# Weights times values of a stick-breaking mixer, computed transposed with two heads on the two halves of the array's columns

**Profile.** How to read it: one execution, slowest core, us unless ns; L and a number is a source line. 1 busy time by engine, 2 the same in 40 slices (tenths; PEclk the granted TensorE clock), 3 DMA queues, 4 the chain that set the end, 5 groups by cost and what they waited for, 6 DMA issues and landing times.

```text
span 2036.8 us, 26261 instructions
## 1 busy us (share of the span) xinstructions
PE 1991.7 (98%) x9408; PEld 1648.0 (81%) x9408; DVE 1166.4 (57%) x1636; ACT 1049.5 (52%) x1601; POOL 50.6 (2%) x106
## 2 busy tenths in 40 slices
PE   7999999999999999999999998999999999999998
PEld 5888778888888878788888887888888888778887
DVE  4555655555655585555565557565556556546554
ACT  5444545544544465644454446554455445535443
POOL 2000000000100000000000000000000000000000
PEclk9999999999999999999999999999999999999999
DMA  6555432655555553455555544255556555425553
GB/s 211 190 187 181 162 124 83 206 185 186 186 186 185 166 179 121 155 186 185 185 186 186 185 148 137 85 166 185 187 171 199 186 188 183 144 84 165 185 185 114
DMA packets 242712, 342.21 MB, mean 168 GB/s; under 512 B 11981, under 2 KB 194906, under 8 KB 242650
## 3 DMA queue, kind: packets, MB, share of 16 engines
q1 hardware_dynamic: 242272, 341.34, 51.8%
q10 hardware_dynamic: 378, 0.02, 0.0%
HBM read 340.27 MB, written 1.05 MB: 168 GB/s over the span
## 4 chain that ended last, share of the span: by engine, by line
PE 93%; DVE 3%; ACT 3%; DMA 1%; issue 0%; SPq 0%; POOLq 0%; POOL 0%; ACTq 0%; DVEq 0%
PE psum L424 83%; PE psum L572 2%; DVE wlo L411 2%; ACT whi L397 1%; PE psum L806 1%; PE psum L455 1%; PE psum L757 1%; PE psum L824 1%; PE psum L1413 1%; PE psum L707 0%; PE psum L761 0%; PE psum L768 0%; DMA raw<-in_ffn_wi 0%; PE psum L827 0%; PE psum L1387 0%
## 5 line engine op out<-in xcount | busy, mean ns | idle before, releaser
L411 DVE SCALAR_TENSOR_TENSOR wlo<-raw,gains,whi 128x512 fp32r<-128x512 f32 (+2 forms) x900 | 611.8, 743 | 357.5 <-ACT whi L397 357.4
L424 PE MATMUL psum<-whi,xT_hi 128*128 128x512 f32 (+1 forms) x1960 | 778.1, 397 | 20.7 <-DVE wlo L411 7.1
L424 PE MATMUL psum<-whi,xT_lo 128*128 128x512 f32 (+1 forms) x1960 | 763.9, 390 | 0.0
L424 PE MATMUL psum<-wlo,xT_hi 128*128 128x512 f32 (+1 forms) x1960 | 761.7, 389 | 0.0
L397 ACT ACTIVATE whi<-raw,gains 128x512 fp32r<-128x512 f32 (+2 forms) x900 | 570.1, 708 | 70.2 <-PE psum L424 64.5
L424 PEld LDWEIGHTS psum<-whi,xT_hi 128*128 128x128 f32 x1960 | 369.3, 188 | 95.2 <-DVE wlo L411 19.2
L424 PEld LDWEIGHTS psum<-whi,xT_lo 128*128 128x128 f32 x1960 | 368.8, 188 | 77.6
L424 PEld LDWEIGHTS psum<-wlo,xT_hi 128*128 128x128 f32 x1960 | 369.7, 189 | 70.8
L407 DVE TENSOR_TENSOR wlo<-raw,whi 128x2048 fp32r<-128x2048 f32 x100 | 229.2, 2292 | 139.2 <-ACT whi L393 139.2
L393 ACT ACTIVATE whi<-raw 128x2048 fp32r<-128x2048 f32 x100 | 191.5, 1915 | 185.8 <-PE psum L424 185.8
L424 PE MATMUL psum<-whi,hidT_hi 128*128 128x512 f32 x640 | 249.7, 390 | 0.0
(11 more groups left out here) (176 smaller groups left out, 861.4 us busy)
## 6 DMA issues: line engine op xcount, KB each, us to landing
raw<-in_ffn_wi SPq DMA_DIRECT2D x352, 512.0 KB, 4.6
raw<-in_ffn_wo SPq DMA_DIRECT2D x176, 512.0 KB, 4.2
raw<-in_sb_w_in SPq DMA_DIRECT2D x48, 512.0 KB, 4.6
raw<-in_ml_w_in SPq DMA_DIRECT2D x24, 512.0 KB, 4.5
raw<-in_sb_w_out SPq DMA_DIRECT2D x16, 512.0 KB, 4.1
raw<-in_ml_w_out SPq DMA_DIRECT2D x8, 512.0 KB, 4.4
raw<-in_mla_w_out SPq DMA_DIRECT2D x8, 512.0 KB, 4.0
raw<-in_mla_w_in SPq DMA_DIRECT2D x4, 512.0 KB, 4.4
```

Of the source, the lines that this page charges most:

```text
L411: last = dve.scalar_tensor_tensor(wlo[:, slot, r], raw[:, slot, r], gain_col(p.gain + k), hi[:, r], op0=ALU.mult, op1=ALU.subtract)
L424: m = pe.matmul(dst, a, b[:, slot, cols], start=first and n == 0, stop=last and n == 2)
```

**Old kernel.**

- time, median of 3: 2039.21 us (2038.03 to 2041.23)
- span of the profiled execution: 2036.8 us
- TensorE matmul (PE) busy: 1991.7 us (98%)
- TensorE weight load (PEld) busy: 1648.0 us (81%)
- VectorE (DVE) busy: 1166.4 us (57%)
- ScalarE (ACT) busy: 1049.5 us (52%)
- share of the chain of waits on PE / DVE / ACT / DMA: 93% / 3% / 3% / 1%
- granted TensorE clock: in the top tenth in all 40 slices of the span

**Task.**

```python
def stick_breaking_attention(x, w_in, w_out):
    q, k, v = jnp.split(x @ w_in, 3, axis=-1)          # to heads
    z = einsum('bhqd,bhkd->bhqk', q, k) * scale
    strict = key_pos[None, :] < q_pos[:, None]
    log_beta = log_sigmoid(z)
    log_fail = where(strict, log_sigmoid(-z), 0.0)
    between = cumsum(log_fail, axis=3, reverse=True) - log_fail
    w = where(strict, exp(log_beta + between), 0.0)
    o = einsum('bhqk,bhkd->bhqd', w, v)
    return o @ w_out

for i in range(DEPTH):
    h = h + 0.5 * swiglu(rmsnorm(h, ln_ffn1[i]), ...)
    h = h + mixer[i % 3](rmsnorm(h, ln_mix[i]))        # 0: stick-breaking
    h = h + 0.5 * swiglu(rmsnorm(h, ln_ffn2[i]), ...)
```

**Change tried.** The values become the stationary operand (64 columns of a head) and the weights the moving one (256 or 128 queries), so that the product comes out with the head's 64 numbers on partitions 0 to 63 (even heads) or 64 to 127 (odd heads) and queries along the columns: the layout of `xT`. The split then reads the product's PSUM bank itself; the copy (`heads`) and the transposes (`y_fill`) go. The buffer of the weights (`sb_e`) gets three slots for two. `values(g)` of every group but the first waits for the split of the group before. The order on TensorE changes: `scores(2)` and piece 11 come ahead of `values(0)`, and `values(3)` lies inside the third output piece.

```diff
-MIX_COLS = 16704
+MIX_COLS = 16896
-        sb_e, at = carve(at, 2, 3 * NCOL)
+        sb_e, at = carve(at, 3, 3 * NCOL)
...
-                    ys += 4
+                    ys += 0 if s.kind == "sb" else 4
...
             def values(g):
-                w3 = sb_e[:, g % 2, :]
+
+                w3 = sb_e[:, g % 3, :]
                 pe.wait_ge(w_done, 4 * s.inst + g + 1)
-                if g >= 2:
+                if g:
                     pe.wait_ge(tr_read, s.norm_fill0 - 4 + g)
                 pe.wait_ge(proj_read, 2 * (s.block0 + (5 if g < 2 else 6)))
-                for t in range(TT):
-                    for hh in range(GROUP):
-                        c = (GROUP * g + hh) * 64
-                        dst = psum[:, SB_AV[g], (t * GROUP + hh) * 64:(t * GROUP + hh + 1) * 64]
-                        i = pe.matmul(dst, w3[:, hh * SEQ + t * P:hh * SEQ + (t + 1) * P], v_sb[:, 0, c:c + 64],
-                                      start=t == 0 and hh == 0, stop=t == 0, skip_group_check=True)
-                        if t:
-                            i = pe.matmul(dst, w3[:, 2 * NCOL + hh * P:2 * NCOL + (hh + 1) * P], v_sb[:, 1, c:c + 64],
-                                          start=False, stop=True, skip_group_check=True)
-                i.then_inc(av_done, 1)
+                for p in range(2):
+                    for kt in range(TT):
+                        for odd in range(2):
+                            hh = 2 * p + odd
+                            c = (GROUP * g + hh) * 64
+                            w0 = hh * SEQ if kt == 0 else 2 * NCOL + hh * P
+                            i = pe.matmul(psum[64 * odd:64 * odd + 64, SB_AV[g], p * SEQ + kt * P:(p + 1) * SEQ],
+                                          v_sb[:, kt, c:c + 64], w3[:, w0:w0 + SEQ - kt * P],
+                                          start=p == 0 and kt == 0, stop=kt == 1, skip_group_check=True)
+                i.then_inc(tr_done, 1)
...
             piece(10)
             remainder(1)
+            scores(2)
+            piece(11)
             values(0)
-            scores(2)
             values(1)
-            piece(11)
-            y_fill(pe, s, 0, 3)
-            y_fill(pe, s, 1, 7)
             remainder(2)
             scores(3)
             pe.wait_ge(w_done, 4 * s.inst + 3)
             out_piece(pe, s, 0)
             values(2)
             remainder(3)
-            y_fill(pe, s, 2, 7)
             out_piece(pe, s, 1)
-            values(3)
-            out_piece(pe, s, 2, {1: lambda: y_fill(pe, s, 3, 7)})
+            out_piece(pe, s, 2, {0: lambda: values(3)})
             out_piece(pe, s, 3)
...
-            def heads(g):
-                dve.wait_ge(av_done, 4 * s.inst + g + 1)
-                dve.tensor_copy(y[:, :, g * SEQ:(g + 1) * SEQ],
-                                psum[:, SB_AV[g], :].rearrange("p (t n) -> p t n", t=TT)).then_inc(y_ready, 1)
...
             conv(12)
-            heads(0)
             absolute(2)
             conv(13)
-            heads(1)
             softplus(2)
             evac(5)
             y_split(dve, s, 0, 3)
...
             conv(15)
-            heads(2)
             y_split(dve, s, 2, 7)
-            heads(3)
             conv(16)
             y_split(dve, s, 3, 7)
```

More of the change, by code:

```diff
@@ L258, in trunk @@
         w_done = sem("w_done")
-        av_done = sem("av_done")
         gate_moved = sem("gate_moved")
@@ L885, in log1p @@
             def log1p(g):
-                e = sb_e[:, g % 2, :]
+                e = sb_e[:, g % 3, :]
                 act.wait_ge(abs_done, 4 * s.inst + g + 1)
@@ L893, in weights @@
                 act.wait_ge(r_done, 4 * s.inst + g + 1)
-                act.activation(sb_e[:, g % 2, :], banks3(SB_Z[g]), ACT.Exp).then_inc(w_done, 1)
+                act.activation(sb_e[:, g % 3, :], banks3(SB_Z[g]), ACT.Exp).then_inc(w_done, 1)
             def conv(n):
@@ L939, in absolute @@
                 dve.wait_ge(z_done, 4 * s.inst + g + 1)
-                magnitude(dve, sb_e[:, g % 2, :], banks3(SB_Z[g])).then_inc(abs_done, 1)
+                magnitude(dve, sb_e[:, g % 3, :], banks3(SB_Z[g])).then_inc(abs_done, 1)
             def softplus(g):
                 dve.wait_ge(ln_done, 4 * s.inst + g + 1)
-                dve.scalar_tensor_tensor(sb_sp[:, g % 2, :], banks3(SB_Z[g]), 0.0, sb_e[:, g % 2, :],
+                dve.scalar_tensor_tensor(sb_sp[:, g % 2, :], banks3(SB_Z[g]), 0.0, sb_e[:, g % 3, :],
                                          op0=ALU.max, op1=ALU.add).then_inc(sp_done, 1)
-            def heads(g):
-                dve.wait_ge(av_done, 4 * s.inst + g + 1)
-                dve.tensor_copy(y[:, :, g * SEQ:(g + 1) * SEQ],
-                                psum[:, SB_AV[g], :].rearrange("p (t n) -> p t n", t=TT)).then_inc(y_ready, 1)
             def conv(n):
```

**Forecast.** TensorE was taken to bound this stretch, with 93% of the chain of waits. Gains of 5.0 and 1.9 us less 1.7, 0.5 and 0.3 gave 4.4 us a mixer, 8.8 for two: 2030.5 us, range 2028.5 to 2038.8.

**Effect.** Change in run time: -0.41%.

| | before | after |
|---|---|---|
| time, median of 6 runs | 2039.10 us (2037.58 to 2043.18) | 2028.95 us (2028.51 to 2035.19) |
| ratio after / before | | 0.9959, 95% interval 0.9945 to 0.9972 |
| span of the profiled execution | 2036.8 us | 2027.2 us |
| TensorE matmul busy | 1991.7 us | 1978.6 us |
| VectorE busy | 1166.4 us | 1160.9 us |

Single runs of one kernel lie up to 7 us apart, and the longer ones show a lower mean granted clock of TensorE (0.996 against 0.998 or 0.999 after the change), so the experiments are compared by a stretch of the traces, from the start of `remainder(1)` to the first fill of the next block, which repeats to 0.02 us as long as the clock stays at its upper level.

What follows compares the result with a forecast made beforehand.

Steps and rivals of the forecast that it cites:

- The overlap: In weights times values, even and odd heads overlap on the array's halves: about 1.3 us a group instead of 2.62.
- Its size: Each group of weights times values gains about 1.25 us with overlap; four groups give 5.0 us a mixer.
- The transposes: Four fills of transposes per mixer, 0.47 us each, go: a gain of 1.9 us.
- The new wait for the weights of group 1: scores(2) follows remainder(1) at once but needs weights(1), ending at 290.6 us: 1.7 us of new waiting per mixer.
- The wait for the split: The 1.5 us wait before the second fill returns before values(1), for group 0's split, and grows about 0.5 us.
- The wait of the last remainder: At remainder(3), whose softplus had little slack, another 0.3 us per mixer is lost.
- The sum: Per mixer 5.0 + 1.9 - 1.7 - 0.5 - 0.3 = 4.4 us; two mixers 8.8 us.
- Without overlap: If even and odd heads do not overlap, only 1.9 - 1.7 = 0.2 us a mixer is left: 2038.8 us.

**Why the prediction was right, and which of its terms were not.**

The prediction was 2030.5 us, 2028.5 to 2038.8; the kernel took 2028.95 us, near the fast edge of that range, and 2031.55 us in a second series of ten runs. The main cause of the gain is that the matmuls of an even and an odd head, on the two halves of the array's columns, run at the same time: a group of weights times values went from 2.63 to 1.54 us on TensorE, the engine that holds the chain there.

- **The overlap.** The prediction gave it as likely but had no row for it. It is there, and it is the cause: the records of an even and an odd head start 6 to 7 ns apart. With the same records in the order of all even heads, then all odd ones, the stretch from the second remainder to the next block took 55.33 instead of 52.80 us (57.03 before the change), although half of the records still overlapped. With the two halves of groups 2 and 3 separated by other matmuls, eight records of one half took 1.44 us, as long as the sixteen of both side by side, and the stretch grew by 3.28 us.
- **Its size: the first mis-sized term.** The prediction took 1.25 us off each group and 5.0 us off a mixer (by its own figures, 2.63 less 1.3 us, it would have been 1.33 and 5.3). Four times 2.63 - 1.54 is 4.4 us. Inside a group the pairs follow each other 0.215 us apart at 256 columns and 0.109 us apart at 128, 1.30 us for eight pairs. The other 0.24 us go to entering and leaving the half-wide shape: 0.09 us in front, 0.05 us more behind the first pair and 0.10 us more behind the last. The prediction had no term for them. The old groups had no such gaps: 0.22 us from the last piece to the group (317.54 to 317.76 us) and 0.11 us from its last record to the remainder, as inside it. The Trainium skill, TensorEngine Tiling (Array Packing), Key Properties, says that a change of tiling mode drains TensorE. The gaps agree with that in kind. The Trainium skill, TensorEngine Tiling (Array Packing), Theoretical Speedup, gives up to 2 times for a dimension of 64. Here it was 2.63 / 1.54 = 1.7 times.
- **The transposes.** Forecast as 1.9 us for the four fills. They had taken 0.36 us (two of them, 335.25 to 335.61 us for one), 0.47 and about 0.6 us (by its records), together 1.8 us, and are gone.
- **The new wait for the weights of group 1.** The scores of group 2, moved ahead of the first group's product, wait for them. Forecast 1.7 us, measured 1.63. But the wait has no price of its own: with the first group's product moved back into this gap, the wait fell to 0.18 us, the one before the second group's product rose from 1.71 to 3.16 us, and that product started 17.31 us after the second remainder, as without that move. What sets it is the chain from the scores of group 2 over softplus and VectorE's list to the split of group 0. As a difference against the old order the term stays right, since the gap was filled with useful work before.
- **The wait for the split.** The second group's product waits for the split of the first one's. Forecast to grow by 0.5 us beyond 1.5; it is 1.71 us, 0.2 us more. The prediction named softplus, the last evacuation and the split on VectorE as what holds it, and that was right: with the split ahead of the last evacuation (and the first group's product early) the stretch shrank by 1.30 us, to 51.50.
- **The wait of the last remainder.** Forecast 0.3 us, and there is none: softplus had ended 1.30 us ahead of this remainder before the change, and ends 0.23 us ahead of it now (at 316.97 us, the remainder starting at 317.20). The slack shrank, but was not used up.
- **The sum.** 4.4 + 1.8 - 1.63 - 0.2 = 4.4 us by these readings, 4.23 us by the stretch; the forecast was 4.4. The gain of the groups was set 0.6 us too high, and the two last waits 0.6 us too high; that these cancelled is luck. The two mixers give 8.46 us where 8.8 were forecast, so by them alone the time would have been about 2030.7 us. The first median lies 1.8 us below this and the second 0.8 us above it, which fits the spread between runs: two of the first six took about 2035 us, five of the ten others 2034 to 2035 us and the rest about 2029 us, and of the 9.6 us between the two profiled executions 0.84 us was there by 22 us, ahead of all changed work.
- **Without overlap** the forecast was a small gain, 0.2 us a mixer. It counted neither the change of shape nor the two last waits of the sum with overlap. With the records of a group one after another it would take about 2.9 us (2.62 us of records and 0.24 us for the shape), more than the 2.63 us before; 4.23 us less four times 1.3 us makes the change a loss of about 1.0 us a mixer. That is an estimate from these rows; no run had all four groups without overlap.

**What to carry to other kernels.**

Where a product is only 64 wide (the values of one head), swap the operands so that the 64 become output partitions, one head on each half of the array's columns, and list the two halves alternately: here the second half was then free, while all of one half followed by all of the other gave back 2.53 of the 4.23 us. Price such a group as half the streaming time plus the change of shape, 0.24 us in this kernel; by that, few long groups pay more than many short ones. When a wait in front of a matmul is filled, look for the chain that ends last at the next one; if that has not moved, the wait only moves.

**What the runs showed of the hardware that was not expected.**

- TensorE starts matmuls of the other half of the columns ahead of those in front of them in the list: with eight even records first, the first odd one started 6 ns behind the fifth even one, 0.21 us ahead of the sixth.
- A single longer wait can cost more than itself. With the first group's product moved back ahead of the scores, the two waits join into one of 3.16 us. In one execution the granted clock of the first mixer fell to 1.2 GHz at about 301.1 us, 2.2 us after TensorE had gone idle, and was back at 2.4 GHz by 308 us; the values of group 1 took 2.76 us instead of 1.45, the stretch 55.63 instead of 52.81 us. The second mixer of the same execution had the same 3.2 us of idle time and kept its clock. Why one fell and the other did not was not tried and stays open.
- The clock also falls away from the attention: in one execution of the changed kernel the third mixer ran at 1.2 GHz from 1284 to 1291 us and around 1300 us, in another not, and their spans differ by the 5.1 us that this accounts for.
